# A state-space projection stage: other PSUM banks, other order of turn, sums, step sizes and loads, and two copies in the FFN moved

**Profiler page.** How to read it: one execution, slowest core, us unless ns; L and a number is a source line. 1 busy time by engine, 2 the same in 40 slices (tenths; PEclk the granted TensorE clock), 3 DMA queues, 4 the chain that set the end, 5 groups by cost and what they waited for, 6 DMA issues and landing times.

```text
span 2305.8 us, 28957 instructions
## 1 busy us (share of the span) xinstructions
PE 2263.0 (98%) x10698; PEld 1848.2 (80%) x10698; DVE 1303.4 (57%) x1716; ACT 1104.0 (48%) x2016; POOL 1319.5 (57%) x950
## 2 busy tenths in 40 slices
PE   8999999999999999899999999999999999999998
PEld 6877878888888788778868888888878888888887
DVE  7356653333335887755558484848763333336677
ACT  4046543333333446555558373747643333333445
POOL 3234288777774654677724242424388777774654
PEclk9999999999999999999999999999999999999999
DMA  5100322323228854233245332323222323228754
GB/s 162 48 26 19 119 87 87 119 87 119 87 101 285 275 150 153 73 110 110 94 148 193 100 102 86 116 82 110 101 83 92 119 87 119 87 101 284 254 147 159
DMA packets 170807, 281.45 MB, mean 122 GB/s; under 512 B 19232, under 2 KB 104108, under 8 KB 168108
## 3 DMA queue, kind: packets, MB, share of 16 engines
q1 hardware_dynamic: 167084, 267.68, 34.5%
q10 hardware_dynamic: 3584, 11.93, 1.3%
HBM read 209.71 MB, written 69.86 MB: 121 GB/s over the span
## 4 chain that ended last, share of the span: by engine, by line
PE 87%; POOL 4%; DVE 4%; issue 2%; DMA 2%; ACT 1%; SPq 0%; POOLq 0%; ACTq 0%; DVEq 0%
PE ps L2194 40%; PE ps L1907 8%; PE ps L1909 8%; PE ps L1908 8%; PE ps L2284 5%; PE ps L2288 5%; PE ps L2280 5%; PE ps L2572 1%; PE ps L2564 1%; POOL p_lo L963 1%; PE ps L2557 1%; POOL p_val L989 1%; PE ps L1930 1%; POOL q_lo L1057 1%; POOL sq L1196 1%
## 5 line engine op out<-in xcount | busy, mean ns | idle before, releaser
L1042 POOL TENSOR_TENSOR s_lo<-s_val,s_hi 128x512 fp32r<-128x512 f32 x154 | 235.6, 1533 | 200.6 <-ACT s_hi L1559 200.4
L2842 DVE TENSOR_TENSOR xres<-ps,xres 128x512 f32<-128x512 f32 x132 | 90.5, 688 | 412.7 <-PE ps L2194 412.7
L938 POOL TENSOR_TENSOR w_lo<-w_raw,w_hi 128x1024 fp32r<-128x1024 f32 x50 | 119.5, 2392 | 267.4 <-ACT w_hi L1230 221.1
L963 POOL TENSOR_TENSOR p_lo<-p_val,p_hi 128x512 fp32r<-128x512 f32 x176 | 238.4, 1363 | 44.7 <-ACT p_hi L1371 33.7
L1371 ACT ACTIVATE p_hi<-p_val 128x512 fp32r<-128x512 f32 x176 | 111.0, 632 | 310.6 <-POOL p_val L989 310.6
L2194 PE MATMUL ps<-xn_hi,p_hi 128*128 128x512 f32 x704 | 189.8, 392 | 4.5 <-ACT xres L1474 4.5
L2194 PE MATMUL ps<-xn_lo,p_hi 128*128 128x512 f32 x704 | 188.9, 390 | 0.0
L2194 PE MATMUL ps<-xn_hi,p_lo 128*128 128x512 f32 x704 | 188.2, 389 | 0.0
L1559 ACT ACTIVATE s_hi<-s_val 128x512 fp32r<-128x512 f32 x154 | 97.0, 630 | 168.2 <-DMA d_val<-in_w_down 88.2
L1907 PE MATMUL ps<-xn_hi,w_hi 128*128 128x512 f32 x400 | 161.2, 403 | 4.2 <-DVE xres L3053 4.2
L2194 PEld LDWEIGHTS ps<-xn_hi,p_hi 128*128 128x128 f32 x704 | 132.0, 188 | 32.3 <-ACT p_hi L1371 5.3
(11 more groups left out here) (361 smaller groups left out, 5572.8 us busy)
## 6 DMA issues: line engine op xcount, KB each, us to landing
s_val<-hidden SPq DMA_DIRECT2D x154, 256.0 KB, 2.9
hidden<-xres SPq DMA_DIRECT2D x20, 1792.0 KB, 6.4
wv_g<-in_w_gate SPq DMA_DIRECT2D x22, 1024.0 KB, 5.1
wv_u<-in_w_up SPq DMA_DIRECT2D x20, 1024.0 KB, 5.1
d_val<-in_w_down SPq DMA_DIRECT2D x70, 256.0 KB, 4.2
rows_v<-in_w_down SPq DMA_DIRECT2D x64, 256.0 KB, 3.7
mdec<-decay_sums SPq DMA_DIRECT2D x32, 512.0 KB, 4.1
xres<-parked_x SPq DMA_DIRECT2D x24, 512.0 KB, 7.1
```

What stands on the lines that cost most here:

```text
L938: pool.tensor_tensor(w_lo[piece.slot][:, :], raw[piece.raw][:, :], f(w_hi[piece.slot][:, :]), ALU.subtract).then_inc(lo_done, 1)
L963: pool.tensor_tensor(p_lo[n][:, :, :], src, f(p_hi[n][:, :, :]), ALU.subtract).then_inc(p_lo_done, 1)
L1042: pool.tensor_tensor(s_lo[i][:, :], s_val[i][:, :], f(s_hi[i][:, :]), ALU.subtract)\
```

**Timings so far.**

| | us |
|---|---|
| median of 3 runs | 2308.04 (2307.09 to 2309.91) |
| profiled execution | 2307.57 |
| its span, first to last instruction | 2305.8 |
| PE busy in the span | 2263.0 |
| mean granted TensorE clock | 0.997 |

**Task.**

```
x = x + attn_pool_mixer(rmsnorm(x))      # sliding-window attention beside a pooling mixer
x = x + ffn(rmsnorm(x))                  # silu(x @ w_gate) * (x @ w_up) @ w_down, hidden 2816
x = x + ssd_mixer(rmsnorm(x))            # state-space layer: projection, conv, scan, gate, out
x = x + ffn(rmsnorm(x))
out = rmsnorm(x)
```

**Patch.** It has seven parts.

1. **Banks.** In the projection the PSUM banks of g and u are exchanged, and with them those of the rows, of dt, of the decay sums and of the first z halves.
2. **Turn.** DVE norms the last tile before the first turn_sums instead of after it; PE turns tile 2 before the third part of bc_sums(0) and tile 3 right behind the first part of bc_sums(1); M1g waits for turn 1 and M1u for turn 3 (they waited for 3 and 1).
3. **Rests.** POOL makes the low parts of M1g and M2g before T4 and that of M1u between the T4; M7g's comes behind M2u's. ACT's order follows.
4. **B and C loads.** They move from slices 12 and 13 to 40 and 41, their splits from 17 and 20 to 46 and 49, and the load of the first gate weights from slice 26 to 62.
5. **Loads and stores on SP.** Each load of a pair's weights stands ahead of the row stores that it stood behind; the first z pieces are loaded before the last stores of u.
6. **Step sizes and scan start.** ACT splits the first z piece before the copy of M6g and does Ln before tap0(g1); tap0(g2) comes last. DVE adds block 12 behind the first steps and block 22 behind dA, does taps(g1) behind the sums and taps(g2) behind token_major(0). POOL splits the second z piece when the sums are read (dts_v 5). PE runs the decay sums right behind z_half(0), then M4g, z_half(1), token_major(0), z_half(2), z_half(3), and waits for taps(g1) only there; chunk 0's y products wait for taps(g2).
7. **FFN copies.** In both layers the copies of M5g and M6g of pair 1 stand right behind that of M1g, ahead of M7g's split.

The core of the diff:

```
-        BC_SLICES = (17, 20)
+        BC_SLICES = (46, 49)
-                    if layer == 0 and s in (12, 13):
+                    if layer == 0 and s in (40, 41):
-                    if layer == 0 and s == 26:
+                    if layer == 0 and s == 62:
                         sp.wait_ge(bc_lo_done, 2)
                         load_q(0, "g")
...
                     load_q(p + 1, "g")
+                    if p:
+                        store_row(row_at(p - 1, "u", 1))
+                        store_row(row_at(p - 1, "u", 2))
                     store_row(row_at(p, "g", 1))
-                    store_row(row_at(p, "g", 2))
                     sp.wait_ge(q_lo_done, q_lo_order.count(0, p, "M4u"))
                     if p + 1 < NQ - 1:
                         load_q(p + 1, "u")
...
-                    store_row(row_at(p, "u", 1))
-                    store_row(row_at(p, "u", 2))
+                    store_row(row_at(p, "g", 2))
+                sp.wait_ge(q_lo_done, q_lo_order.count(0, NQ - 1, "M4g"))
+                load_piece(0, 0)
+                load_piece(0, 1)
+                store_row(row_at(NQ - 2, "u", 1))
+                store_row(row_at(NQ - 2, "u", 2))
...
+                q_lo_of(0, "M1g")
+                q_lo_of(0, "M2g")
                 turn_t4(0)
                 turn_t4(1)
-                q_lo_of(0, "M1g")
+                q_lo_of(0, "M1u")
                 turn_t4(2)
                 turn_t4(3)
+                q_lo_of(0, "M2u")
                 q_lo_of(0, "M7g")
-                q_lo_of(0, "M2g")
                 turn_lo3(0)
-                q_lo_of(0, "M1u")
-                q_lo_of(0, "M2u")
                 q_lo_of(0, "M4g")
...
                 copy_out(1, "M1g")
+                copy_out(1, "M5g")
+                copy_out(1, "M6g")
                 p_hi_of(1, "M7g")
...
                     p_hi_of(p, "M2u")
-                    copy_out(p, "M5g")
-                    if p == 1:
-                        copy_out(p, "M6g")
+                    if p > 1:
+                        copy_out(p, "M5g")
...
                 bc_sums(0, 0, 1, range(4, NK))
+                turn_T(2)
                 bc_sums(0, 0, 2)
-                pe.wait_ge(down_added, add_order.count(0, "M3", 2, 4, 1))
                 bc_sums(1, 0, 0)
-                turn_T(2)
+                turn_T(3)
                 bc_sums(1, 0, 1)
                 bc_sums(1, 0, 2)
-                turn_T(3)
...
                 if g == 0:
                     z_half(0)
+                    decay_sum_rows()
                     q_product(NQ - 1, "M4g")
                     z_half(1)
-                    decay_sum_rows()
+                    pe.wait_ge(dts_v, 5)
+                    token_major(0)
+                    z_half(2)
+                    z_half(3)
                     pe.wait_ge(taps_done, row_at(NQ - 1, "g", 1) + 1)
-                    token_major(0)
-                    pe.wait_ge(taps_done, row_at(NQ - 1, "g", 2) + 1)
-                    for i in Z_BEFORE[True]:
-                        z_half(i)
+                    z_half(4)
...
+                last_norm()
                 turn_sums(0)
                 turn_rests(0)
-                last_norm()
                 turn_sums(2)
...
                 if g == 0:
                     pool.wait_ge(q_c_ready, q_c_order.count(0, NQ - 2, "22u"))
                     lo(piece(0))
-                    pool.wait_ge(q_full, q_order.count(0, NQ - 1, "M7g"))
+                    pool.wait_ge(dts_v, 5)
                 lo(piece(1))
```

More of the change, by code:

```diff
@@ L490, in trunk @@
                         + Q_LAST + [(NQ - 1, "M4g")])
[L491 to L497, removed]
+        Q_ROUNDS = ([(1, "M1g"), (0, "M4u")] + [(1, n) for n in ("M2g", "M5g", "M6g", "M3g", "M7g")]
+                    + [(p + s, n) for p in range(1, NQ - 1)
+                       for s, n in ((0, "M1u"), (0, "M4g"), (0, "M2u"), (0, "M5u"), (0, "M6u"), (0, "M3u"), (0, "M7u"),
+                                    (1, "M1g"), (0, "M4u"), (1, "M2g"), (1, "M5g"), (1, "M6g"), (1, "M3g"), (1, "M7g"))]
+                    + [(NQ - 1, "M4g")])
+        q_hi_order = Order([(0, n) for n in ("M5g", "M6g", "M3g", "M1g", "M2g", "M7g", "M1u", "M2u", "M4g", "M5u", "M6u",
+                                             "M3u", "M7u")] + Q_ROUNDS)
+        q_lo_order = Order([(0, n) for n in ("M5g", "M6g", "M3g", "M1g", "M2g", "M1u", "M2u", "M7g", "M4g", "M5u", "M6u",
+                                             "M3u", "M7u")] + Q_ROUNDS)
         q_sum_order = Order([(p, m, n) for p in range(NQ) for m in "gu"[:1 + (p < NQ - 1)] for n in (5, 6, 3, 7)])
@@ L820, in q_stage, with load_piece @@
                             .then_inc(wdt_loaded, 16)
-                    store_row(row_at(p, "u", 1))
-                    store_row(row_at(p, "u", 2))
+                    store_row(row_at(p, "g", 2))
[4 more added lines that the diff above has]
+                store_row(row_at(NQ - 2, "u", 2))
+            def load_piece(g, k):
+                piece = Piece(SSD0 + g * GP + k)
+                if k in Z_PIECES:
+                    load(piece, blocks[:, :, g * BG + zc + k, :])
+                else:
+                    load(piece, rows[:, g * BG + k - BG, :])
             ffn(0)
@@ L839, in load_decay @@
                                  decay_sums[g:g + 1, c, :].to_broadcast([P, HG * P])).then_inc(decay_loaded[c % 2], 16)
[L841 to L845, removed]
                 if g == 0:
-                    sp.wait_ge(q_lo_done, q_lo_order.count(0, NQ - 1, "M4g"))
-                    load_piece(0)
-                    load_piece(1)
                     sp.wait_ge(q_full, q_order.count(0, NQ - 1, "M7g"))
@@ L1696, in q_stage @@
                 table(ACT.Silu)
+                tap0(0)
                 q_hi_of(0, "M1g")
-                tap0(0)
+                q_hi_of(0, "M2g")
                 q_hi_of(0, "M7g")
-                q_hi_of(0, "M2g")
                 tap0(1)
-                for i in range(4):
-                    turn_hi("T3", i)
+                turn_hi("T3", 0)
+                turn_hi("T3", 1)
                 q_copy(0, "M1g")
                 q_hi_of(0, "M1u")
+                turn_hi("T3", 2)
+                turn_hi("T3", 3)
                 row_silu(0)
@@ L1792, in q_stage @@
                         .then_inc(dts_a, 1)
+                tap0(row_at(p, "g", 2))
             ffn(0)
@@ L2545, in ssd_group @@
                     pe.wait_ge(out_added, t.count("out"))
-                    for i in Z_BEFORE[False][1:]:
+                    for i in Z_BEFORE[1:]:
                         z_half(i)
@@ L2998, in ffn, with taps @@
                 q_stage(lambda: plain(NT - 1))
+            def taps(i):
+                g, k = ROWS[i]
+                full, row = flat(row_banks(i)), row_buffer(i)
+                dve.wait_ge(tap0_done, i + 1)
+                for shift in range(1, CONV):
+                    tap = GC_TAP + k * CONV + CONV - 1 - shift
+                    ins = dve.scalar_tensor_tensor(row[:, shift:], full[:, 0:S - shift], gconst[:, g, tap:tap + 1],
+                                                   row[:, shift:], ALU.mult, ALU.add)
+                    if shift < CONV - 1:
+                        step(ins)
+                    else:
+                        ins.then_inc(taps_done, 1)
             def q_stage(last_norm):
@@ L3328, in ssd_group @@
                 token_major(0)
+                if g == 0:
+                    taps(row_at(NQ - 1, "g", 2))
                 for c in range(NT):
```

89 lines of the change are left out of this document (39 added, 50 removed).

**Predicted.** PE was taken to set the end, so only its waits and slow-clock stretches could be won: 4.4 + 0.9 + 6.7 + 2.8 + 6.5 = 21.3 us off 2307.57. Predicted time 2286.5, range 2279 to 2296.

**Outcome.** New time over old: 0.9934, so faster.

The changed kernel takes 2292.47 us (median of 4 runs, 2291.52 to 2293.42) against 2307.57 for the kernel before on the same chip: a ratio of 0.9934, with an interval of 0.9917 to 0.9952. Its profiled execution has a span of 2291.6, 14.2 under that of before. Faster, as forecast, and in the range; but 15.1 us were gained where the sum forecast 21.3.

What follows compares the result with a forecast made beforehand.

Steps and rivals of the forecast that it cites:

- FFN copies: FFN, pair 1: moved copies win 1.9 us in layer 0 and lose 1.0 in layer 1, together +0.9.
- The scan's term: Step sizes and scan start: tap waits and slow clock go, net gain 6.5 us, bounds 4.0 to 7.7.
- POOL's sums do not get faster: FFN, layer 0: POOL's sums hold M5g(2)'s split, so only 1.9 of a possible 4.7 us is won.
- The full payback (2281): Rival in the FFN: POOL keeps up, copies give 5.4 us more, time 2281; chance 0.12.
- Loads of B, C and the gate weights: Down stage: the excess of 4.43 us around these loads and splits goes; gain 4.4, bounds 0 to 4.4.
- the loads' cost only moves: Rival in the down stage: the same 4.4 us comes back at the new place, time 2291; chance 0.15.
- PE has no idle time ... so the loads and the two splits find room: Down stage, window 800 to 900: DMA at half its share, POOL 56 of 100, supporting the 4.4 us gain.
- Turn and low parts: Projection start: the turn's wait goes (1.7 us), POOL's reordered low parts give 5.0; gain 6.7, bounds 5.5 to 7.3.
- Loads ahead of stores: Projection, second pair: earlier load of the up weights removes PE's wait on ACT's copy; gain 2.8 us, bounds 1.5 to 3.1.
- The slower rival: Projection: row stores delayed behind loads hold ACT's tap0 and then PE, 2314.7 us; chance 0.03.
- That transfer can start only by the date of the sums, which I work out 5.9 earlier: Scan start: decay sums' transfer releases chunk 0's masks; with 0.6 of chunk slack the net gain is 6.5 us.
- The clock: Rival: clusters of short waits in the FFN and at the decay sums lower PE's clock, losing 5.0, 2291.7 us; chance 0.09.

Runs made afterwards that it cites:

- the first trace: First profiled execution of the changed kernel, without further edits: span 2291.6 us; the kernel's median is 2292.47 us.
- the second execution: The changed kernel run again unedited: 2292.45 us (2290.83 to 2292.97), span 2291.2.

**Why the prediction was right or wrong, step by step.**

**The number.** It lies in the range partly by luck. The scan's term came to 0.2, far under its own lower bound of 4.0, and the loads were 1.8 short; these two miss by 8.1 together. The time stays under 2296 because that end allows for three misses of 4.4, 2.4 and 2.5 at once, and the copies did not miss.

**FFN copies.** Right in sign and size in both layers, +1.9 and -1.2, and in form: short waits before M6u, M3u and M7u,

```profile
347.09 1.16 PE L2206 MATMUL ps<-comb_hi,p_hi 128*128 128x512 f32 x4 [0.79 <-ACT xres L1483]
...
350.15 1.16 PE L2206 MATMUL ps<-xn_hi,p_hi 128*128 128x512 f32 x4
...
354.40 1.17 PE L2206 MATMUL ps<-comb_hi,p_hi 128*128 128x512 f32 x4 [1.27 <-ACT xres L1483]
```

Against the pitch of 0.2267 per matmul (2.72 / 12) PE is late by 0.95, 0.21 and 1.42 at these three, where the working behind the forecast allowed 4.7 less 1.9 = 2.8 in all; they come to 2.6. But in layer 0 the size is right because two errors cancel. "delays POOL's low part by some 0.3" was too small: against the run with the copy behind the split, it was 2.0 on the split and 1.2 on M7u. And "POOL's sums do not get faster" was wrong by about as much: in that run, which is 0.5 ahead there, M5g(2)'s split stands at 351.94, not at 353.54, so 1.1 earlier. (Its 0.53 for the split and 0.6 for the copy are exchanged; the sum is the same.) The full payback (2281) was not there, for the reason given, ACT's order behind POOL's sums.

**Loads of B, C and the gate weights.** The excess of 4.43 did go: M2 and M5 stand 29.92 and 30.08 apart. The rival *the loads' cost only moves* was right in part: 1.3 came back in the first trace, 2.9 in the second. The step that failed is "PE has no idle time ... so the loads and the two splits find room". The row was read for PE, DMA and POOL; its DVE column, 78.39 of 100, is a mean over groups M6, M4, M7 and the start of M3, and M4 by itself had 5.8 us of reserve for the 6.6 us of DVE time that the two splits cost there (30.66 against 24.10). The first gate weights were the smaller part: 0.2 to 1.6 in M7.

**Turn and low parts.** 7.1 for 6.7, or 6.7 with the 0.4 at the first bc_sums. By place the sum was right, 2.3 ahead of the first product for 1.7 and 4.8 behind it for 5.0. By cause it was not: undoing "POOL ... now these come first" brings back 2.0, not 5.0, and undoing the last norm's place nothing. The rest is put down to PE's earlier turns by exclusion, not by a run of its own.

**Loads ahead of stores.** 3.1 for 2.8; undone, a wait of 2.7 came back in that pair alone. The slower rival did not show: no wait of ACT on a row store, PE none.

**Step sizes and scan start.** The first half was right: the waits for the taps and the slow stretch behind them went, the new wait at the decay sums is 0.53 for 0.8, and PE had won 7.4 at the end of the z halves for the 6.9 of the sum. What failed is the step "That transfer can start only by the date of the sums, which I work out 5.9 earlier": the date of the sums was taken for the date of the masks, with the transfer's length of before. The transfer got 4.2 longer, since the sums now reach the DMA engines while 3 MB of rows are on them. So the first mask, 17.1 us earlier (1195.51 to 1178.43), had won only 1.8 over the 15.3 of the stage's start, where 6 were the sign. In the kernel before, with the copy 10.4 behind the first row load, the store took 4.1. Of the 6.3 that are missing 2.2 are the new slow stretch at 1198: the second execution, without it, gains 2.4 in the stage. The other 4.1 are the store: with the second half of the rows behind the masks the stage gains 6.6 over the kernel before, where 6.5 were forecast.

The Trainium skill, "DMA: Bandwidth & Descriptors", section "Queues, rings and completion order", says that each DMA engine takes turns between queues packet by packet, and that a DMA's completion is signalled only after every earlier write of that engine, across its queues. By the first alone the small store would slip in between the rows; by the second its bytes could move and its signal would still wait for them. The trace shows the bytes themselves late: none of ACT's 272 packets ran from 1166 to 1170, beside 825 of SP's. So the first by itself does not describe this case, and the delay does not need the second; what held the bytes back no run here tells.

**The clock.** The rival had the place wrong and the mechanism half. Behind the short waits of the FFN the granted clock was 1.00 in 296 to 360. In the first trace it dropped once, behind the wait of 2.52 in the scan (0.51 from 1198 to 1205, which cost some 2.2 us), and after the same wait in a second execution it did not.

**What to carry to other kernels.**

When work that feeds a transfer is pulled forward, look at what else is on the DMA engines at its new date: a small store that others wait for should be issued ahead of large loads that nobody wants yet, even if they are in another queue. When work is moved into a stretch "with room", read the room of each engine that shares a resource with it, group by group, not as a mean over the stretch: here POOL's 2.4 us were paid by DVE. And a wait that only stands in front of a later one is free: 2.1 us at the decay sums cost nothing as long as the rows set the date of the masks.

**What the runs showed of the hardware.**

A store of 128 KB on ACT's queue let its waiter go 7.9 us after the copy that makes its data when 3 MB of loads on SP's queue had been issued 3 to 4 us before, and 2.8 us after when half of that was issued later. None of its packets moved in the first 3.4 us behind that copy's end, while SP's queue moved 1.62 MB in 4 us. A DVE step of 0.42 or 0.78 us on two SBUF inputs took 2.50 and 2.32 beside a POOL operation of 2.49 and 2.40. After the same sequence of waits (2.5, then 1.0 or 1.4) the granted clock fell in one execution (mean 0.83 over 20 us) and stayed at 1.00 in another of the same program.
